# Moving the first attention's mask from TensorE products to VectorE operands, with two stage borders rearranged

**Trace summary.** One profiled execution on the slowest core, in us unless ns is written; L12 is line 12 of the kernel. 1 busy time (PEld: TensorE's weight loads), 2 busy tenths in 40 slices (PEclk: granted clock), 3 DMA queues, 4 the chain that ended last, 5 costly groups with the idle time before them and its releaser, 6 DMA issues. The chain is left out here.

```text
span 3586.8 us, 43584 instructions
## 1 busy us (share of the span) xinstructions
PE 3257.0 (91%) x15488; PEld 2483.1 (69%) x15488; DVE 2200.4 (61%) x4049; ACT 1407.9 (39%) x2383; POOL 899.7 (25%) x832
## 2 busy tenths in 40 slices
PE   4999999899999998995889999997897899999798
PEld 4799888656666665784667787886775566666486
DVE  7111011366666666432189999995774689998666
ACT  5000001134444444212157999442555233333354
POOL 0111111356455451000321333334321311211000
PEclk9999999899999999997999999998998799999899
DMA  5322223565454442446211235364233622422344
GB/s 205 106 80 76 82 88 119 138 139 131 103 125 107 102 97 93 138 132 226 72 51 45 83 106 186 99 173 145 92 118 98 176 58 65 99 61 57 122 147 132
DMA packets 331914, 400.80 MB, mean 112 GB/s; under 512 B 100324, under 2 KB 249188, under 8 KB 319124
## 3 DMA queue, kind: packets, MB, share of 16 engines
q1 hardware_dynamic: 259256, 288.60, 28.5%
q10 hardware_dynamic: 67488, 78.03, 7.1%
q0 software_dynamic: 4960, 31.46, 3.2%
HBM read 265.39 MB, written 132.62 MB: 111 GB/s over the span
## 5 line engine op out<-in xcount | busy, mean ns | idle before, releaser
L2238 PE MATMUL f_pO<-f_PT,f_vv 128*128 128x512 f32 (+3 forms) x944 | 382.0, 487 | 22.2 <-ACT f_PT L2268 22.2
L2332 DVE TENSOR_REDUCE f_mxc<-f_pM 128x1 f32<-128x512 f32 (+2 forms) x448 | 239.9, 540 | 218.1 <-PE f_pM L2167 127.4
L2268 ACT ACTIVATE f_PT<-f_pS 128x512 f32<-128x512 f32 (+3 forms) x472 | 221.3, 472 | 353.4 <-PE f_pS L2206 173.8
L2893 DVE TENSOR_SCALAR_CACHE_REDUCE sharedI<-xI,TI 128x768 bf16<-128x768 f32 (+10 forms) x276 | 339.6, 1297 | 5.5 <-DVE TI L2899 5.2
L2697 PE MATMUL cbank<-hT_high,cw_hi 128*128 128x512 f32 x800 | 318.5, 398 | 19.1 <-DVE cw_lo L2852 6.8
L583 PE MATMUL p_bank<-hT_high,p_w_hi 128*128 128x512 f32 (+1 forms) x768 | 304.5, 396 | 30.5 <-DVE p_w_lo L706 30.5
L2268 ACT ACTIVATE n_PT<-n_pS 128x512 f32<-128x512 f32 (+4 forms) x352 | 176.7, 504 | 362.1 <-PE n_pS L2218 199.0
L2697 PE MATMUL cbank<-hT_high,cw_lo 128*128 128x512 f32 x800 | 315.8, 395 | 0.0
L2697 PE MATMUL cbank<-hT_low,cw_hi 128*128 128x512 f32 x800 | 315.5, 394 | 0.0
L2238 PE MATMUL n_pO<-n_PT,n_vv 128*128 128x512 f32 (+4 forms) x704 | 308.6, 520 | 0.0
L583 PE MATMUL p_bank<-hT_low,p_w_hi 128*128 128x512 f32 (+1 forms) x768 | 303.5, 395 | 0.0
(11 more groups left out here) (423 smaller groups left out, 7305.4 us busy)
## 6 DMA issues: line engine op xcount, KB each, us to landing
f_zz<-scratch_z ACTq DMA_DIRECT2D x128, 128.0 KB, 2.9
c_w_first<-in_w_in_dram SPq DMA_DIRECT2D x26, 512.0 KB, 4.4
cw_raw<-in_w_in_dram SPq DMA_DIRECT2D x25, 512.0 KB, 4.4
p_w_raw<-in_w_in_dram SPq DMA_DIRECT2D x22, 512.0 KB, 4.2
lent<-scratch_qkb POOLq DMA_DIRECT2D x40, 256.0 KB, 10.7
scratch_z<-p_stage ACTq DMA_DIRECT2D x32, 256.0 KB, 2.4
scratch_qk_high<-p_stage ACTq DMA_DIRECT2D x32, 256.0 KB, 2.6
scratch_qk_low<-p_stage_low ACTq DMA_DIRECT2D x32, 256.0 KB, 3.2
```

The source lines that it names most:

```text
L2238: pe.matmul(pO[:, B % 2, c0:c1], lhsT=vv[0:nk, b, kt, :], rhs=PT[0:nk, u % PR, c0:c1], start=(kt == 0 and not heads[h].local), stop=(heads ...
L2268: act.activation(PT[0:nk, u % PR, c0:c1], pS[0:nk, u % SR, c0:c1], ACT.Exp, scale=0.125).then_inc(s_ex, 1)
L2332: v.tensor_reduce(to, pM[:, n % 2, 0:wd], AX.X, ALU.max).then_inc(s_mx, 1)
L2893: own_.up(v.tensor_scalar(junk_v[:, own_.at % 2, 0:(i + 1) * P], scores(i), T[:, j:j + 1], None, compare, ALU.add, accum_out=count[:, j:j ...
```

**Old kernel.**

| What | us |
|---|---|
| Three runs: median (lowest to highest) | 3589.8 (3586.64 to 3595.63) |
| Profiled execution: its time / its span | 3588.72 / 3586.8 |
| PE busy | 3257.0 (91%) |
| DVE busy | 2200.4 (61%) |
| ACT busy | 1407.9 (39%) |
| POOL busy | 899.7 (25%) |

**Reference program.**

```
# first block, S = 2048, d = 64, 8 + 8 heads
s = einsum('bhqd,bhkd->bhqk', q, k) * d**-0.5 + cum[q] - cum[k]
s = where(key_pos <= q_pos, s, -inf)              # causal heads ("plain")
oa = softmax(s) @ v * silu(za)

rel = q_pos - key_pos                              # sliding window ("local"), rotated q and k
s = where((rel >= 0) & (rel < 128), s, -inf)
ob = softmax(concat([s, sink]))[..., :-1] @ v * silu(zb)

x = x + gate * rms_norm(concat([oa, ob]) @ w_out, g_post)
```

**Patch.** In the first attention the four mask products are gone. For chunks that cross the diagonal or the window VectorE's maximum becomes an add of the mask and a maximum in one operation; for such units VectorE takes the smaller of the probability and 3e38 and multiplies it by a mask of ones and zeros, in place in `PT`, before TensorE uses it. The values follow the scores by three steps and not two, with four buffers of `PT` and not three. 256 of 448 chunks and 280 of 472 units have a mask.

Two borders change as well. In the stage that turns the rows for the second block's projections, the four stores of 2 MB move from GpSimd's queue to the sync engine's. In the second output stage all of the weights are loaded before the stage begins, the second half over the second attention's mask tile once its maxima are done, and the first turned input is loaded ahead of everything else in the stage.

```diff
+            def load_turned(n, b, r, first=False):
+                if n == 0 and not first:
+                    return
...
+            load_turned(0, 0, 0, first=True)
             skeleton(parts + ((2, load_turned), (-1, store), (1, load_rows)), load_vectors)
...
-        @block.gpsimd
-        def _(gp):
-            for k in range(DC - MORE, DC, 2):
-                gp.dma_start(more[:, k - (DC - MORE):k - (DC - MORE) + 2, :],
-                             w_out[0, k * P:(k + 2) * P, :].rearrange("(k p) n -> p k n", p=P)).then_inc(s_w[k // 2], 16)
...
+            for b in range(2, NT // NB):
+                for j in range(NB):
+                    sp.wait_ge(s_lo[j], b + 1)
+                for part in range(2):
+                    sp.dma_start(HT[part, b - 2], blocks[part][b][:].bitcast(F32)).then_inc(stored, 16)
...
-            for b in range(2, NT // NB):
-                for j in range(NB):
-                    gp.wait_ge(s_lo[j], b + 1)
-                for part in range(2):
-                    gp.dma_start(HT[part, b - 2], blocks[part][b][:].bitcast(F32)).then_inc(stored, 16)
...
-    PVLAG, TAIL, SR, PR = (2, 10, 3, 3) if rel is None else (3, 11, 3, 4)
+    PVLAG, TAIL, SR, PR = 3, 11, 3, 4
...
+            last_mask = m.sb(n_("lastmask"), [P, QB4], BF16)
+            junk = maskf[:].rearrange("p z a b -> p (z a b)").bitcast(BF16).rearrange("p (z k) -> p z k", z=2)
...
+        def has_mask(u):
+            h, j, kt = sw.units[u]
+            return rel is not None or heads[h].local or kt >= 4 * j
+
+        masked_before = [sum(has_mask(x) for x in range(u)) for u in range(U + 1)]
...
+                if j == 2 and h == NH - 1 and late:
+                    sp.wait_ge(s_mx, len(sw.chunks))
+                    for to, src, loaded in late:
+                        sp.dma_start(to, src).then_inc(loaded, 16)
...
-                if hd.local:
-                    own_mask = mask[:, 0].rearrange("p a b -> p (a b)")[:, 2 * P - wd:2 * P]
-                    last = pe.matmul(bank, lhsT=identb[:], rhs=own_mask, start=False, stop=True, skip_group_check=True)
-                elif rel is None and c == sw.parts(h, i) - 1:
-                    last = pe.matmul(pM[:, n % 2, wd - P:wd], lhsT=identb[:], rhs=mask[:, 0, 1], start=False, stop=True,
-                                     skip_group_check=True)
...
-                if hd.local:
-                    a = P if kt == 4 * j - 1 else 0
-                    near_mask = mask[:, 1].rearrange("p a b -> p (a b)")[:, a:a + c1 - c0]
-                    last = pe.matmul(bank, lhsT=identb[:], rhs=near_mask, start=False, stop=True, skip_group_check=True)
-                elif rel is None and kt >= 4 * j:
-                    last = pe.matmul(pS[:, k, c0:c0 + P], lhsT=identb[:], rhs=mask[:, 1, 0], start=False, stop=True,
-                                     skip_group_check=True)
...
-                pe.wait_ge(s_ex if rel is None else s_masked, u + 1)
+                pe.wait_ge(s_ex, u + 1)
+                if has_mask(u):
+                    pe.wait_ge(s_masked, masked_before[u + 1])
...
-                if rel is None:
+                if rel is not None:
+                    at = OFF[i] + i * NMETA + c * QB4
+                    seen = chosen[:, at:at + wd]
+                elif heads[h].local:
+                    seen = mask[:, 0].rearrange("p a b -> p (a b)")[:, 2 * P - wd:2 * P]
+                elif c == sw.parts(h, i) - 1:
+                    seen = last_mask[:, QB4 - wd:QB4]
+                else:
                     v.tensor_reduce(to, pM[:, n % 2, 0:wd], AX.X, ALU.max).then_inc(s_mx, 1)
-                else:
-                    at = OFF[i] + i * NMETA + c * QB4
-                    if n >= 2:
-                        v.wait_ge(s_mx, n - 1)
-                    v.tensor_tensor_reduce(junk[:, n % 2, 0:wd], pM[:, n % 2, 0:wd], chosen[:, at:at + wd], 1.0, 3.0 * NEG,
-                                           ALU.add, ALU.max, accum_out=to).then_inc(s_mx, 1)
+                    return
+                if n >= 2:
+                    v.wait_ge(s_mx, n - 1)
+                v.tensor_tensor_reduce(junk[:, n % 2, 0:wd], pM[:, n % 2, 0:wd], seen, 1.0, 3.0 * NEG,
+                                       ALU.add, ALU.max, accum_out=to).then_inc(s_mx, 1)
 
             def masked(u):
                 h, j, kt = sw.units[u]
                 (c0, c1), nk = sw.columns(h, j, kt), sw.keys(j, kt)
-                if h == 0 and kt == 0:
-                    v.wait_ge(s_mt[j], 32)
-                at = MASK_AT[j, kt] - mask_tile_col(j, kt)
+                if not has_mask(u):
+                    return
+                if rel is not None:
+                    if h == 0 and kt == 0:
+                        v.wait_ge(s_mt[j], 32)
+                    at = MASK_AT[j, kt] - mask_tile_col(j, kt)
+                    ones = mkt[0:nk, at + c0:at + c1]
+                elif heads[h].local:
+                    a = P if kt == 4 * j - 1 else 0
+                    ones = mask[:, 1].rearrange("p a b -> p (a b)")[:, a:a + c1 - c0]
+                else:
+                    c1, ones = c0 + P, mask[:, 1, 0]
                 v.wait_ge(s_ex, u + 1)
                 p = PT[0:nk, u % PR, c0:c1]
-                v.scalar_tensor_tensor(p, p, CAP, mkt[0:nk, at + c0:at + c1], ALU.min, ALU.mult).then_inc(s_masked, 1)
+                v.scalar_tensor_tensor(p, p, CAP, ones, ALU.min, ALU.mult).then_inc(s_masked, 1)
...
-                if rel is not None and 0 <= u - 1 < U:
+                if 0 <= u - 1 < U:
                     masked(u - 1)
...
-        lent, s_lent = m.sb("lent2", [P, DC // 2, D]), [m.sem(f"o2_w_lent{i}") for i in range(DC // 4)]
-        stage_attend(nc, used, "n_", [latent(h) for h in range(H)], 2, lent, lent_weights(w_out_2, lent, s_lent),
-                     rel=(MK, MKT, BV, BVT))
-        stage_out(nc, used, "o2_", GA2, RRT, GHT, w_out_2, X1, out[0], lent, s_lent, ln=(ln_g, ln_b))
+        lent, s_lent = m.sb("lent2", [P, DC // 2, D]), [m.sem(f"o2_w_lent{i}") for i in range(DC // 2)]
+        chosen = m.sb("n_chosen", [P, OFF[NT] + NT * NMETA], BF16)
+        over = chosen[:, 0:DC * D].bitcast(F32).rearrange("p (k n) -> p k n", n=D)
+        stage_attend(nc, used, "n_", [latent(h) for h in range(H)], 2, lent, lent_weights(w_out_2, lent, s_lent[0:2]),
+                     late=lent_weights(w_out_2, over, s_lent[2:4], DC // 2), rel=(MK, MKT, BV, BVT, chosen))
+        stage_out(nc, used, "o2_", GA2, RRT, GHT, w_out_2, X1, out[0],
+                  lambda k: lent[:, k, :] if k < DC // 2 else over[:, k - DC // 2, :], s_lent, ln=(ln_g, ln_b))
```

More of the change, by code:

```diff
@@ L760, with stage_out @@
 DN_ALPHA = 2.0 ** 0.25
-def stage_out(nc, used, tag, gated_T, part, gates, w_out, rows_in, rows_out, lent, s_lent, gate_row=None, ln=None):
+def stage_out(nc, used, tag, gated_T, part, gates, w_out, rows_in, rows_out, wraw, s_w, gate_row=None, ln=None):
     HW = D // 2
@@ L771, in stage_out @@
         n_ = lambda s: tag + s
-        MORE = DC - lent.shape[1]
-        more = m.sb(n_("wraw"), [P, MORE, D]) if MORE else None
         w_hi, w_lo = m.sb(n_("whi"), [P, DC, D], F32R), m.sb(n_("wlo"), [P, DC, D], F32R)
@@ L787, in stage_out @@
         pY = m.ps(n_("pY"), [P, 2, D])
-        s_w = s_lent + [m.sem(n_(f"w_loaded{i}")) for i in range(MORE // 2)]
         s_wh, s_wl = m.sem(n_("w_high")), m.sem(n_("w_low"))
@@ L818, in skeleton @@
             turns(range(0, NT + BEHIND))
-        def wraw(k):
-            return lent[:, k, :] if k < DC - MORE else more[:, k - (DC - MORE), :]
         block = own.enter_context(nc.Block())
@@ L838, in load_parts @@
                                  src.rearrange("(k p) t -> p k t", p=P)[:, :, at]).then_inc(s_in[b], 16)
-            def load_turned(n, b, r):
+            def load_turned(n, b, r, first=False):
+                if n == 0 and not first:
+                    return
                 if n >= 2:
@@ L1791, in skew, with stage_attend @@
     return flat[P - 1:P - 1 + P * (PITCH - 1)].rearrange("(q u) -> q u", u=PITCH - 1)[:, 0:width]
-def stage_attend(nc, used, tag, heads, NB, lent, ahead, rel=None, turns=None, sinks=None):
+def stage_attend(nc, used, tag, heads, NB, lent, ahead, late=(), rel=None, turns=None, sinks=None):
     meta = 0 if rel is None else NMETA
@@ L1824, in stage_attend @@
             mask = m.sb(n_("mask"), [P, 2, 2, P], BF16)
+            last_mask = m.sb(n_("lastmask"), [P, QB4], BF16)
+            junk = maskf[:].rearrange("p z a b -> p (z a b)").bitcast(BF16).rearrange("p (z k) -> p z k", z=2)
         else:
-            MK, MKT, BV, BVT = rel
+            MK, MKT, BV, BVT, chosen = rel
             rq = lent[:, 0:2].rearrange("p a b -> p (a b)")
-            chosen = m.sb(n_("chosen"), [P, OFF[NT] + NT * NMETA], BF16)
             mkt = m.sb(n_("mkt"), [P, MASK_COLS], BF16)
@@ L1862, in stage_attend @@
             s_mt = [m.sem(n_(f"turned_masks_loaded{j}")) for j in range(NJ)]
-            s_masked = m.sem(n_("probabilities_masked"))
```

(16 more changed lines are left out.)

**Predicted.** The prediction took TensorE to bound the first attention's plain heads and VectorE its local heads. Its terms, -29 us TensorE, +58 us VectorE and -21 us borders, summed to +8 us, giving 3598 us, range 3562 to 3636 us.

**Effect.** Slower: a run takes 0.96% more time than it did.

| What | Before | After |
|---|---|---|
| Median of the runs, us (lowest to highest) | 3589.05 (3586.64 to 3595.63) | 3625.03 (3618.62 to 3629.29) |
| Ratio to before, 95% interval | 1 | 1.0096 [1.0076, 1.0116] |
| Profiled execution's span, us | 3586.8 | 3627.3 |
| First attention, first score product to last value product, us | 729.1 | 794.3 |
| Last turned row to last product of the next projections, us | 87.8 | 73.2 |

The last two lines take each head from its first exponential on ScalarE to the next head's first, from the 472 rows of `f_PT<-f_pS`; the last head ends where its last exponential starts. The kernel became 1.0% slower. The first attention lost 65 us and the two borders gave some 23 us back.

The account below looks back on a forecast made before the run.

Parts of the forecast that it names:

- Bounds of the stage: First attention: TensorE bounds plain heads (10.00 of 10 us), VectorE bounds local heads' stretches (9.85) with none to spare.
- TensorE's gain: First attention's plain stretches: removing mask products saves about 3.6 us per head, -29 us for eight heads.
- VectorE's cost: First attention's local heads: mask multiplications and longer maxima add 7.5 us a head, less at the last two, +58 us.
- longer maxima: First attention's local heads: maxima that also add the mask cost VectorE some 1 us more a head.
- Borders: TensorE's waits before the second block's projections and last output stage shorten by 13 and 8 us.
- The sum and the verdict: Whole kernel: +8 us; chances 0.47 for slower, 0.33 for faster, 0.20 for no change within 0.3%.

**Why the prediction was right and where it was wrong.**

The main cause: VectorE's new multiplications, which take probabilities and mask both from SBUF, are held up by GpSimd, which at that time rotates and splits the next local head. With both engines' full work the masks' move to VectorE costs 57.5 us (3625.03 against 3567.55 us for a kernel with the rearranged borders alone); with GpSimd's work cut in both kernels to 16 of every 512 columns, for all local heads but the first, it costs 9.2 us (3565.48 against 3556.27 us). So about 48 of the 57.5 us exist only while GpSimd works beside them.

- **Bounds of the stage.** The prediction took plain heads as bound by TensorE and local heads as bound by VectorE, with nothing to spare. Right: after the change a late stretch of a plain head shows TensorE at 10.00 us of 10 and VectorE at 3.24, a local one VectorE at 9.88 and TensorE at 5.58.
- **TensorE's gain, taken as -29 us in plain heads.** Near where nothing disturbs it: with GpSimd's work cut, removing the mask products (with the longer lag) shortened the eight plain heads from 489.6 to 469.9 us, which is -20; most from the third on lost 3.2 us each, against 3.6 us forecast, and the first two 1.6 us or less. In the changed kernel itself they only went from 522.3 to 510.9 us, because the hold-up reaches into the beginnings of plain heads: in one such stretch VectorE was busy for 9.97 us and GpSimd for 9.92 us of 10, and TensorE's granted clock was 0.51, the 1.2 GHz level.
- **VectorE's cost, taken as +58 us in local heads from 256- and 128-column multiplications and some 1 us a head for longer maxima.** This is the step that failed. The price per multiplication came from means in the second attention (316 ns for 144 columns, 509 ns for 272), with neighbours overlapping, and was treated as a fixed price. It missed in both directions: undisturbed, a multiplication takes about 0.27 us (128 columns) or 0.42 us (256), and the local heads grew by 36 us (216.7 to 252.4); beside GpSimd's two-input operations it takes about 1.0 us, up to 1.49, and the local heads grew by 76 us (193.4 to 269.6). The second attention's means were a mixture themselves: of its 272-column multiplications the 28 clear of GpSimd's operations took 438 ns and the 4 that began under a two-input one 1010 ns. The same stretches of the profile before that showed VectorE at 9.85 us of 10 also showed GpSimd at 9.36, and the prediction did not use that column. The longer maxima cost less than taken: VectorE's time in them was 239.9 us over the stage before and 244.3 us after.
- **Borders, taken as -13 and -8 us.** Right: the waits of TensorE fell from 21.48 to 6.81 us and from 24.11 to 15.39 us, and the borders alone made the kernel 24.6 us faster.
- **The sum and the verdict.** +8 us were forecast, +36 measured (3625.03 us, inside the range of 3562 to 3636). Slower was the likeliest outcome forecast and is what happened, but by more than four times the size, and that the direction came true is luck: without the hold-up, which the prediction did not have, the masks' move cost 9.2 us and the borders gave back 24.6, which by these two numbers would have made the kernel faster. The whole can be put together from differences of medians: borders -24.6, then masks added in the maxima, with the values a step later, -33 (3534.4 against 3567.55), then the multiplications +91 (3625.03 against 3534.4), which makes +33; before itself stood at 3589 and 3592 us in the two sets of runs.

The mechanism, as the traces show it: a 256-column multiplication that began 0.24 us into a GpSimd subtraction of 1.44 us ended 0.28 us after that subtraction's end, 1.48 us long in all, and a multiplication of that width is 0.42 us long when GpSimd is idle. Of the 122 multiplications that began under a cast or a two-input operation of GpSimd, 121 ended 0.14 to 0.15 us (128 columns) or 0.28 to 0.29 us (256 columns) after that operation's end, wherever in it they began: they waited for its end and were not merely slowed. The six that had begun before GpSimd's operation did took 0.23 to 0.29 us, as when it is idle. The reciprocals on VectorE, with one SBUF input, stay between 893 and 954 ns throughout the stage. The addition of a mask with a maximum, whose scores are in PSUM, takes 420 ns for 256 columns on average, and the seven of that width that began beneath a two-input operation of GpSimd took 418 ns. The Trainium skill, "SBUF — State Buffer", section "Who interferes with whom", says that a VectorE instruction with two SBUF inputs contends with a GpSimd instruction that reads SBUF, and not with one that only writes there, and that the later of the two is fully blocked. The traces agree: multiplications that began beside GpSimd's casts and two-input operations ended a fixed time after these, while those that began beside its DMA issues took 0.22 to 0.29 us (128 columns) and 0.42 to 0.43 us (256), as when it is idle, and the two that began beside a memset of GpSimd, which only writes, took 0.29 us (128 columns).

What stays open: the share of the values' longer lag (three steps after the scores in place of two) in the 33 us, and how much of the loss the slower clock behind TensorE's waits added by itself; neither was tried. The traces give the second a size: of the changed kernel's first attention TensorE was busy for 686.6 us at a mean granted clock of 0.90, and for 653.6 us at 0.93 with GpSimd's work cut. So 33 of the 58 us between the two stages show as longer TensorE work on the same products, and the rest as idle time.

**What to carry to other kernels.**

Before work goes to VectorE, ask for each operation how many of its inputs lie in SBUF, and what GpSimd does at that time: the operation with one input in PSUM kept its 0.42 us and moving it paid 33 us (with a longer lag), the one with two inputs in SBUF went from 0.42 us to 0.61 us on average and 1.49 us at most, and cost 91 us. Take a price from instructions that met the same neighbours as the new ones will, not from a group's mean. And where a change has two halves with separate instructions, price and try each by itself: here one half was worth keeping.

**What the hardware showed that was not expected.**

- The hold-up takes nearly all of its cost from VectorE: in the first attention GpSimd's subtractions into `f_QL` went from 1273 to 1360 ns and those into `f_KL` from 1310 to 1323 ns, while multiplications that began beneath GpSimd's two-input operations took about 1.0 us in place of 0.27 to 0.42.
- An operation that was there before the change had been paying as well: the last multiplication of each block (`f_G`, two inputs in SBUF) took 629 ns on average in the kernel with only the borders rearranged and 453 ns once GpSimd's work was cut there.
